# Modulation slots by twos, and ten weight homes through the first mixture layer

### What is the reference?

```python
def adaln(c, w, b, n):
    m = jax.nn.silu(c) @ w + b
    return jnp.split(m[:, None, :], n, axis=-1)
...
        sh1, sc1, g1, sh2, sc2, g2 = adaln(c, p['w_mod'][l], p['b_mod'][l], 6)
        h = modulate(rmsnorm(x, p['g_mix'][l]), sh1, sc1)
...
            o, s_new = retention_mixer(h, pos, s0, p['w_ret_in'][l], p['w_ret_out'][l])
...
            o = fox_mixer(h, shared, pos, p['w_fq'][l - N_A_LAYERS], p['w_fo'][l - N_A_LAYERS])
        x = x + g1 * o
        h = modulate(rmsnorm(x, p['g_ffn'][l]), sh2, sc2)
        x = x + g2 * hier_moe(h, p['w_rg'][l], p['w_re'][l], p['w_e_gate'][l], p['w_e_up'][l], p['w_e_down'][l])
```

### What was edited?

Modulation slots are taken two at a time: the products of slot i fill strips 0 and 1, those of slot i + 1 strips 2 and 3 of one bank; there is one copy for two slots, and two turning products, against a constant `fold2` of 18 columns, in place of four. Slots in the stream are reordered so that two modulation slots always follow each other. The homes of the slots come from a plan, `HOMES`: ten homes from the first output slot of the retention layer (`S_RO`) to the end of the first mixture layer, six after it, ten in the second mixture layer. The eight first key pages are fetched when the far homes have been used for the last time in the first mixture layer.

```diff
+SPANS = [(0, S_WIDE0, R), (S_WIDE0, S_KVM, RL), (S_KVM, S_MOE1, R), (S_MOE1, SLOTS, RL)]
+def plan_homes():
+    homes, last, times, r = [], {}, [0] * RL, 0
+    for lo, hi, size in SPANS:
+        order = [(r + j) % R for j in range(R)] + list(range(R, size))
+        for n in range(lo, hi):
+            at = order[(n - lo) % size]
+            homes.append((at, times[at], last.get(at)))
+            last[at] = n
+            times[at] += 1
+            if at < R:
+                r = (at + 1) % R
+    return homes
...
+            stream(S_RET + 2, S_WIDE0, R)
+            for n in range(S_WIDE0, S_WIDE0 + RL):
+                if n == S_WIDE0 + R:
+                    for r in range(SB):
+                        sp.wait_ge(state_out[r], 16 * len(range(r, NS * RH, SB)))
+                    sp.wait_ge(sp_stored, 16 * RH)
+                    sp.wait_ge(pieces_ready, RH)
+                    sp.wait_ge(o_scaled, RH)
+                    result(sp, "sam_norm")
+                fetch(n)
+            stream(S_WIDE0 + RL, S_KVM, RL)
+            for n in range(S_KVM, S_KVM + R):
+                fetch(n)
+            stream(S_KVM + R, S_MOE1, R)
...
-            for r in range(SB):
-                pool.wait_ge(state_out[r], 16 * len(range(r, NS * RH, SB)))
-            pool.wait_ge(pick_ready, 1)
-            pool.wait_ge(sp_stored, 16 * RH)
-            for r in range(PAGES):
-                load_page(kcache, r, page_of(r))
...
             far_weights(0)
+            for r in range(PAGES):
+                page_id = page_of(r)
+                if r % 2 == 0:
+                    last = max(n for n in range(S_WIDE0, S_KVM) if HOMES[n][0] == R + r // 2)
+                    pool.wait_ge(slot_used, last + 1)
+                load_page(kcache, r, page_id)
...
+                by_tile = ps[:, 2 * i * NC:(2 * i + 4) * NC].rearrange("p (s m c) -> p m s c", s=2, m=2)
                 for m in range(2):
-                    ins = nc.tensor.matmul(ps[:, (2 * i + m) * NC:(2 * i + m + 1) * NC],
-                                           mrow[:, (MODS[g][2] + i) % 2, m * P:(m + 1) * P],
-                                           c_("fold")[:, 0:NC], start=True, stop=True)
-                if i == MODS[g][1] - 1:
+                    ins = nc.tensor.matmul(by_tile[:, m],
+                                           mrow[:, (MODS[g][2] + i) // 2 % 2, m * P:(m + 1) * P],
+                                           c_("fold2"), start=True, stop=True)
+                if i == MODS[g][1] - 2:
                     ins.then_inc(full, 1)
...
-                for i in range(lo, n if hi is None else hi):
+                for i in range(lo, n if hi is None else hi, 2):
                     take_slot(slots[i])
-                    w = slot(slots[i])
                     ps, full = begin(("row", g, i))
+                    w = [slot(slots[i + s]) for s in range(2)]
                     for k in range(KT):
-                        rows = slice(k % MG * MW, k % MG * MW + MW)
-                        mm(ps[rows, 0:256], cs[:, k, :], w[:, k, :], k < MG, k >= KT - MG,
-                           full if k == KT - 1 else None)
+                        for s in range(2):
+                            strip = (2 * s + k % 2) * MW
+                            if s and k == 0:
+                                pe.wait_ge(home(slots[i + 1])[1], home(slots[i + 1])[2])
+                            done = None if k < KT - 1 else full if s else slot_used
+                            mm(ps[strip:strip + MW, 0:256], cs[:, k, :], w[s][:, k, :], k < 2, k >= KT - 2, done)
                     if i:
-                        mod_turn(g, i - 1)
-                    if i == n - 1:
+                        mod_turn(g, i - 2)
+                    if i == n - 2:
                         mod_turn(g, i)
```

More of the change, by code:

```diff
@@ L65 @@
 S_FQ = S_KVM + 8
-S_M1B = S_FQ + 1
 S_KV = S_FQ + 8
@@ L71 @@
 S_MOE1 = S_M1D + 4
+S_WIDE0 = S_RO
 SLOTS = S_MOE1 + 3 * NE
-QK_AT = [S_RET + i for i in (0, 2, 4, 6, 8, 9, 10, 11)]
+QK_AT = [S_RET + i for i in (0, 1, 4, 5, 8, 9, 10, 11)]
+FQ_AT = [S_FQ + i for i in (0, 1, 4, 5)]
 V_AT = [S_RET + 12 + i for i in range(8)]
@@ L76 @@
 FO_AT = [S_FO + i for i in (0, 3, 6, 7)]
-MOD_AT = {"m0a": [S_M0A + i for i in range(8)], "m0b": [S_RET + i for i in (1, 3, 5, 7)],
+MOD_AT = {"m0a": [S_M0A + i for i in range(8)], "m0b": [S_RET + i for i in (2, 3, 6, 7)],
           "m0c": [S_RET + 20 + i for i in (5, 6, 8, 9, 11, 12, 14, 15)], "m0d": [S_M0D + i for i in range(12)],
-          "kvm": [S_KVM + i for i in range(8)], "m1b": [S_M1B + 2 * i for i in range(4)],
+          "kvm": [S_KVM + i for i in range(8)], "m1b": [S_FQ + i for i in (2, 3, 6, 7)],
           "m1c": [S_FO + i for i in (1, 2, 4, 5, 8, 9, 10, 11)], "m1d": [S_M1D + i for i in range(4)]}
@@ L96 @@
 _at = 0
-for _name, _n in (("ident", P), ("ones", P), ("fold", P // MG), ("eps", 1),
+for _name, _n in (("ident", P), ("ones", P), ("fold", P // MG), ("fold2", 2 * NC), ("eps", 1),
                   ("minus", NS), ("of_sample", NS), ("of_head", 4), ("of_piece", 3), ("cosq", T), ("sinq", T),
@@ L113 @@
 SH1, SC1, GT1, SH2, SC2, GT2 = range(6)
+SPANS = [(0, S_WIDE0, R), (S_WIDE0, S_KVM, RL), (S_KVM, S_MOE1, R), (S_MOE1, SLOTS, RL)]
[11 more added lines that the diff above has]
+    return homes
+HOMES = plan_homes()
 class Turns:
@@ L135, in mods @@
     def mods(g, lo=0, hi=None):
-        for i in range(lo, MODS[g][1] if hi is None else hi):
-            t.add(("row", g, i), (X1, X2)[(MODS[g][2] + i) % 2])
+        for i in range(lo, MODS[g][1] if hi is None else hi, 2):
+            t.add(("row", g, i), (X1, X2)[(MODS[g][2] + i) // 2 % 2])
         if lo == 0:
@@ L145, in plan_turns @@
             t.add(("qk", i, m), L[(2 * i + m) % 4])
-        if i < 4:
-            mods("m0b", i, i + 1)
+        if i in (1, 3):
+            mods("m0b", i - 1, i + 1)
     def spread(p):
@@ L218, in moe @@
         if l == 0:
-            mods("m0d", 0, 5)
+            mods("m0d", 0, 6)
         else:
@@ L227, in moe @@
         if l == 0:
-            mods("m0d", 5, 9)
+            mods("m0d", 6, 10)
         else:
@@ L233, in moe @@
         if l == 0:
-            mods("m0d", 9)
+            mods("m0d", 10)
         else:
@@ L264, in plan_turns @@
             t.add(("fq", i, m), L[(2 * i + m) % 4])
-        mods("m1b", i, i + 1)
+        if i % 2:
+            mods("m1b", i - 1, i + 1)
     t.add("flogit", X1)
@@ L603, in home @@
         def home(n):
[L605 to L611, removed]
+            r, times, _ = HOMES[n]
+            if r < R:
+                return ring[:, r, :], slot_in[r], 16 * (times + 1)
+            return far_ring[:, r - R, :], far_slot_in[r - R], 16 * (times + 1)
         def slot(n, rows=KT):
@@ L657, in rest_of_constants @@
                 sp.dma_start(wsm[:], wsmall).then_inc(rest_in, 16)
[L659 to L680, removed]
+            def fetch(n):
+                r, _, before = HOMES[n]
+                if r < R or n >= S_MOE1 + RL or S_WIDE0 + RL <= n < S_KVM:
+                    sp.wait_ge(slot_used, before + 1)
@@ L681, in _, with stream @@
                 to, arrived, _ = home(n)
                 sp.dma_start(to, wstream[n]).then_inc(arrived, 16)
[L683 to L692, removed]
+            def stream(lo, hi, size):
+                laps = (hi - lo) // size
+                with sp.Fori(0, laps) as lap:
+                    for n in range(lo, lo + size):
+                        sp.wait_ge(slot_used, lap * size + (n - size + 1))
+                        to, arrived, _ = home(n)
+                        sp.dma_start(to, wstream[ds(lap * size + n, 1)].rearrange("a p n -> p (a n)")) \
+                            .then_inc(arrived, 16)
+                for n in range(lo + laps * size, hi):
+                    fetch(n)
@@ new lines, in _ @@
+            for n in range(R, S_RET + 2):
+                fetch(n)
+            rest_of_constants()
+            stream(S_RET + 2, S_WIDE0, R)
[7 more added lines that the diff above has]
+                    result(sp, "sam_norm")
+                fetch(n)
@@ L693, in _ @@
+            stream(S_WIDE0 + RL, S_KVM, RL)
+            for n in range(S_KVM, S_KVM + R):
+                fetch(n)
+            stream(S_KVM + R, S_MOE1, R)
+            for n in range(S_MOE1, S_MOE1 + RL):
+                if n == S_MOE1 + R:
+                    result(sp, ("pv", NS - 1))
+                fetch(n)
+            stream(S_MOE1 + RL, SLOTS, RL)
             for i in range(KT // 2):
@@ L1091, in moe @@
                 if l == 0:
-                    mods("m0d", 2, 5)
+                    mods("m0d", 2, 6)
                 else:
@@ L1268, in _ @@
             for i in range(4):
-                take_slot(S_FQ + 2 * i)
+                take_slot(FQ_AT[i])
                 for m in range(2):
-                    columns(("fq", i, m), S_FQ + 2 * i, m, h, KT if i + m == 0 else None)
-                mods("m1b", i, i + 1)
```

(16 more changed lines are left out.)

### What does the profiler show before the change?

How to read it: one execution, slowest core, us unless ns; L and a number is a source line. 1 busy time by engine, 2 the same in 40 slices (tenths; PEclk the granted TensorE clock), 3 DMA queues, 4 the chain that set the end, 5 groups by cost and what they waited for, 6 DMA issues and landing times.

```text
span 1299.8 us, 19324 instructions
## 1 busy us (share of the span) xinstructions
PE 1190.2 (92%) x6970; PEld 703.3 (54%) x6982; DVE 466.5 (36%) x1232; ACT 215.4 (17%) x450; POOL 136.5 (11%) x262
## 2 busy tenths in 40 slices
PE   5899887899999899999999998987788989999996
PEld 3787564477786444444446765653356544444443
DVE  1223435541103444444445020034322535444444
ACT  2001224432103210000003110023212310000002
POOL 3331011110000100000000023224300000000000
PEclk9899999899999999999999999999889899999999
DMA  9956485787646999999999789999946379999993
GB/s 361 340 202 260 146 290 177 275 293 288 249 154 241 363 390 420 419 420 419 419 419 375 263 335 414 350 358 406 377 192 259 130 317 419 420 419 420 419 420 143
DMA packets 74947, 421.79 MB, mean 325 GB/s; under 512 B 9432, under 2 KB 10728, under 8 KB 36464
## 3 DMA queue, kind: packets, MB, share of 16 engines
q1 hardware_dynamic: 44064, 315.12, 60.7%
q0 software_dynamic: 29728, 101.20, 20.6%
q10 hardware_dynamic: 1072, 4.31, 0.8%
HBM read 398.43 MB, written 22.14 MB: 324 GB/s over the span
## 4 chain that ended last, share of the span: by engine, by line
PE 69%; DMA 21%; issue 4%; DVE 3%; ACT 2%; POOLq 1%; POOL 1%; ACTq 0%; SPq 0%; DVEq 0%
PE bank L803 65%; DMA ring<-wstream 13%; DMA arena<-wstream 3%; DMA arena<-kcache 2%; DMA arena<-vcache 2%; PE bank L860 2%; ACT arena L1445 1%; POOLq L729 1%; DVE arena L1803 1%; POOL arena L732 1%; DMA x<-x_in 0%; PE bank L1203 0%; ACT h L1474 0%; ACTq L1660 0%; PE bank L1370 0%
## 5 line engine op out<-in xcount | busy, mean ns | idle before, releaser
L803 PE MATMUL bank<-arena 128*32 128x256 f32 (+10 forms) x2304 | 360.7, 435 | 43.3 <-DMA arena<-vcache 16.1
L803 PE MATMUL bank<-ring,arena 128*64 128x512 f32 (+2 forms) x1568 | 325.3, 556 | 19.8 <-DMA ring<-wstream 7.6
L803 PEld LDWEIGHTS bank<-arena 128*32 128x32 f32 (+5 forms) x2304 | 187.7, 141 | 199.3 <-issue 125.3
L803 PEld LDWEIGHTS bank<-ring,arena 128*64 128x64 f32 (+2 forms) x1568 | 117.4, 139 | 211.1 <-issue 164.0
L803 PE MATMUL bank<-h,ring 128*128 128x264 f32 x640 | 152.4, 398 | 3.6 <-DVE h L1748 3.6
L803 PEld LDWEIGHTS bank<-h,ring 128*128 128x128 f32 x640 | 124.1, 196 | 27.1 <-DVE h L1748 3.7
L1445 ACT ACTIVATE arena<-bank 128x256 f32<-128x256 f32 (+3 forms) x151 | 67.3, 455 | 358.4 <-PE bank L803 279.5
L803 PE MATMUL bank<-arena,ring 128*128 128x264 f32 x512 | 120.3, 394 | 0.7 <-DVE arena L2340 0.7
L803 PEld LDWEIGHTS bank<-arena,ring 128*128 128x128 f32 x512 | 98.0, 193 | 20.1 <-issue 2.5
L2115 DVE TENSOR_TENSOR x<-x,bank 128x264 f32<-128x264 f32 x256 | 104.9, 427 | 11.0 <-PE bank L803 8.9
L2129 DVE TENSOR_TENSOR arena<-bank,arena 128x256 f32<-128x256 f32 x32 | 13.6, 424 | 222.5 <-ACT arena L1600 222.5
(11 more groups left out here) (255 smaller groups left out, 709.2 us busy)
## 6 DMA issues: line engine op xcount, KB each, us to landing
ring<-wstream SPq DMA_DIRECT2D x260, 1024.0 KB, 9.3
arena<-wstream SPq DMA_DIRECT2D x36, 1024.0 KB, 18.6
arena<-kcache POOLq DMA_DIRECT2D x64, 512.0 KB, 8.0
arena<-vcache POOLq DMA_DIRECT2D x64, 512.0 KB, 6.6
arena<-state POOLq DMA_DIRECT2D x28, 512.0 KB, 4.4
ss_out<-arena POOLq DMA_DIRECT2D x28, 512.0 KB, 6.5
xn<-state POOLq DMA_DIRECT2D x4, 512.0 KB, 5.1
ss_out<-xn POOLq DMA_DIRECT2D x4, 512.0 KB, 7.8
```

What stands on the lines that cost most here:

```text
L803: ins = nc.tensor.matmul(out, w, rhs, start=start, stop=stop, skip_group_check=True)
```

### How fast was the old version?

| | |
|---|---|
| time, median of 3 runs (lowest to highest) | 1300.61 us (1298.69 to 1308.63) |
| profiled execution: its own time | 1301.48 us |
| profiled execution: its span | 1299.8 us |
| granted TensorE clock, mean | 0.968 |
| TensorE matmul busy (PE) | 1190.2 us, 92% |
| VectorE busy (DVE), ScalarE busy (ACT) | 466.5 us, 36%; 215.4 us, 17% |
| moved by the DMA queues | 421.79 MB, mean 325 GB/s |
| chain that ended last | PE 69%, DMA 21%, issue 4%, DVE 3%, ACT 2% |

### Did it help?

The edit saved 1.2% of the run time.

The changed kernel takes 1286.48 us (median of 4 runs, 1283.02 to 1288.28), the kernel before 1304.31 us in the same comparison (median of 4, 1298.69 to 1308.63). The ratio is 0.9884, 95% interval 0.9855 to 0.9914: 1.2% faster, 0.9% to 1.5%. Compared again later, ten runs against 31, the medians were 1288.02 and 1301.09 us, ratio 0.9901 (0.9871 to 0.9930).

A forecast was written before the change was run, and what follows sets the result against it. Bounds: the stream in the first mixture layer's steady part (14.98 us against TensorE's 14.43), TensorE itself in the modulation groups (1.54 us a slot). Sum: 1301 - 9 - 6 + 1 = 1287 us, range 1278 to 1298.

The forecast's parts named there:

- the modulation slots by twos: Modulation groups: halved turns save about 0.27 us a slot; about 34 of 56 slots count, 9 us.
- the ten homes: First mixture layer: four more slots lie ready; twelve rounds at 0.55 us over TensorE's pace are 6.6 us, counted as 6.
- the first group: First group ends with two slots' products after the last arrival, and pairs release their first slot only at their end: +1 us.
- The turn's term: Modulation groups: of 1.54 us a slot the turn takes 0.54 us; halving the turning products saves about 0.27 us a slot.
- Groups in which the saving is eaten: First eight slots wait for the stream, some 14 others stand before VectorE or ScalarE waits; about 34 of 56 are left.
- The way to the other side: Late pages share queues with last expert pair and kvmod slots: loses the stream's 6 us, costs up to 10 more; about 1306.
- room in the queues: End of the first mixture layer: room for the late key pages, since at 720 to 740 us queues moved 220 GB/s.
- The second mixture layer: Second mixture layer: keeps its order and its stream; no term in the sum.

### Why was the forecast right?

The forecast was 14 us, 1301 to 1287: 9 from the modulation slots by twos, 6 from the ten homes, 1 lost in the first group. The main cause of the measured gain of 13 to 18 us (medians 1304.31 to 1286.48 us, and 1301.09 to 1288.02 us) is twofold, and the parts were run alone: the twos gave 8.8 us, and ten homes gave 4.3 us more, which in the first mixture layer show as 6.5 us.

**Multiplying, copying and turning modulation slots by twos.** With this alone, six homes and early pages, the kernel took 1292.29 us, 8.8 us under the kernel before (ratio 0.994, 0.9916 to 0.9963). The forecast was 9 us. It took two slots to win 0.54 us, all from the turn, in 34 of 56 slots. Measured in a place without waits two slots win 0.67 us, 10.30 to 9.63: 0.45 from the turn and 0.22 from the rest, as a kernel with the twos but four turns showed (10.08). The turn's term was thus a fifth too large, and a gain that the forecast didn't count stood in for it: two slots' products last 1.87 us in one piece (1.86 us before, where no turn lay between them), and 1.00 us each with a turn behind them. At 0.67 us, 8.8 us are 13 pairs of slots and not the 17 of the forecast. So the sum of 9 us came out with the gain of a pair too small and the number of pairs too large, and that is partly luck. How much of it is the turn's isn't settled either: in whole runs, with ten homes, the twos with four turns won 7.2 us (1297.97 to 1290.80) and the halved turns only 2.8 us more (to 1288.02), each uncertain by about 3 us. That the twos pay is shown; that halving the turns is what pays, as the forecast had it, is shown only for the places without waits.

**Ten homes.** The forecast was that TensorE in the first mixture layer would go at its own 14.43 us a pair in place of the stream's 14.98 us, worth 6 us. It did: the layer went from 258.7 to 252.2 us, 6.5 us, and 251.5 in a second profile; without its start, where the clock varies, it is 6.1 to 6.7 us. With the twos but six homes the layer took 258.2 us. With six homes and the pages moved as in the change it took 265.6 us, at 14.96 us a pair, so the slots lying ready did it and not the pages' absence. In whole runs the homes are worth 4.3 us on top of the twos (1292.29 to 1288.02 us), uncertain by some 3 us; alone on the kernel before 3.1 us, within the runs' uncertainty.

**The first group, +1 us.** Not seen, and too small to see: the first query and key products of the retention layer began at 38.08 and 37.73 us in two profiles of the change, 37.76 us before, and from 36.40 to 40.36 us in the other kernels with twos.

**Groups in which the saving is eaten.** Right in kind. The forecast left out 22 slots, whose saving the stream (the first eight) or waits for VectorE and ScalarE would eat; in the kvm group, the eight slots behind the first mixture layer, it was the stream too. TensorE there waits 4.1 us for slots (3.2 in a second profile) where before it waited for none, and from the layer's end to the last key product the change takes 170.8 us, before 170.9, though TensorE is busy some 3.8 us less. The waits stay when the pages are fetched later (3.9 us), and are there with six homes and early pages (3.7 us) and with ten homes and single slots (2.8 us). Part of that evenness is the clock. Before, the first 32 records of the fq products took 9.91 us and the next 32 took 7.39, in a stretch (709 to 720 us) with a granted clock of 0.69; in the change, whose fq products ran at 1.00, it was 30 records of modulation products in the group that took 3.51 us in place of 1.93.

**The way to the other side.** The forecast named late pages that share the queues with the last expert pair and the kvm slots, for up to 16 us. The mechanism is real: with six homes it cost the layer 4.5 us. With ten homes it costs the last pair 1.0 to 1.6 us, and some 2 us until the fq products (the second layer's queries) begin, which start 23.8 us after the layer with still later pages and 25.5 to 25.8 us in the change. The key products hardly suffered for it: they waited 8.1 us for pages before, 8.4 and 9.5 us in the change's two profiles. That the layer's end has room in the queues was right only of 720 us and later: from 660 to 700 us they were full in the change (1.02 of their time, 416 and 420 GB/s), and before they were full from 660 to 680 and from 700 to 720 us (1.01, 417 and 420 GB/s). The forecast had read the room 31 us behind the layer's end, which is not where the pages go.

**The second mixture layer** was to stay as it is: 272.8 us from its sorting products to the end before, 271.6 and 272.5 after.

What stays open: how the 8.8 us of the twos divide over the kernel between the turns, the products, the copies and the new order of the slots in the stream, which no run has alone; why the group behind the layer waits for the stream with the twos alone and with the homes alone; and how much still later pages gain: 1281.12 us of four runs lies under all ten of the change, but the intervals overlap.

### What carries over to other kernels?

Where rounds on a stream are only a few per cent slower than the engine's own, 14.98 against 14.43 us here, a deeper lead at the stage's start can pay for the whole stage: ten homes in place of six held it for all but the last of 16 pairs. Memory that is borrowed for it must be filled again for its old use, and that refill lands where the stage's last slots do; look at the queues' share of exactly those microseconds, not of the next stage. And the group of small slots that followed the full stage began to wait for the stream, 2.8 to 4.1 us, in every kernel here that changed either part: count a gain there only if the slots are already in.

### What did the runs show of the hardware?

A turning product hardly costs by its columns: with 9 columns a record lasted 257 ns, with 18 columns 264 ns (medians over the kernel), and half as many products of twice the width took half the time, 0.46 us in place of 0.91. Both widths load 128x128 weights, 192 ns a load; that this is what a product costs is likely, but no run had other weights.

The profiles scatter by the granted clock in stages with many short waits. The start of the first mixture layer, up to its second pair, has the same work in all kernels and took 28.8 us at a mean granted clock of 1.00, 30.1 at 0.94, 31.7 at 0.89 and 32.9 at 0.86. From near the end of the key products to the second sorting products, the windows view of the change's second profile and of the kernel with four turns:

```profile
838.62:1011.48 172.86, 136.62 (x1242) 82.24 (x1243) 59.92 (x217) 44.49 (x125) 33.55 (x64) 0.94 0.79 306
```

```profile
843.19:1022.79 179.60, 144.78 (x1266) 87.61 (x1267) 59.97 (x217) 45.26 (x126) 33.87 (x64) 0.89 0.78 297
```

The stretch took 172.9 us at a mean granted clock of 0.94 and 179.6 us at 0.89 (there with twelve turning products more), and 174.8 us at 0.92 in the change's first profile, while over the whole mixture layers all profiles show 0.98 to 1.00. Full speed is 2.4 GHz and the other level 1.2 GHz, so a mean between is a share of time at the lower one. The Trainium skill, "TensorE: Matmul & The Clock Gate", section "What's actually happening", has these two levels and says that the gate follows how busy the array was; the traces agree in that the low means lie in this stage, in which TensorE often stands still for a copy or a page (busy 137 of 173 us and 145 of 180 us), and not in the mixture layers (245 of 251 us). A difference of a few microseconds between two single profiles in such a stage is no evidence for either theory.
